# Issuing the first key unit's transfers from ScalarE instead of SyncE

**Trace summary.** One profiled execution on the slowest core, in us unless ns is written; L12 is line 12 of the kernel. 1 busy time (PEld: TensorE's weight loads), 2 busy tenths in 40 slices (PEclk: granted clock), 3 DMA queues, 4 the chain that ended last, 5 costly groups with the idle time before them and its releaser, 6 DMA issues.

```text
span 672.2 us, 7480 instructions; the slowest of 8 cores (667.7 to 672.2 us)
## 1 busy us (share of the span) xinstructions
PE 539.3 (80%) x2606; PEld 246.7 (37%) x2606; DVE 155.2 (23%) x268; ACT 130.3 (19%) x231; POOL 20.7 (3%) x31
## 2 busy tenths in 40 slices
PE   3999999999999999799998676665656666567675
PEld 2875677532357668233332122211112121112121
DVE  3697664735121110321111001001001000000000
ACT  5582343222122122222111011001001000000000
POOL 0100100200102000000000000000000000000000
PEclk9999999999999999799999899899999999998889
DMA  8999999999999999999999999999999999999996
GB/s 225 285 330 317 328 332 311 306 324 328 328 332 335 321 331 334 319 334 338 321 328 338 325 330 341 327 317 341 332 324 337 329 332 337 325 330 312 319 327 213
DMA packets 56900, 215.77 MB, mean 321 GB/s; under 512 B 3488, under 2 KB 3616, under 8 KB 56864
## 3 DMA queue, kind: packets, MB, share of 16 engines
q1 hardware_dynamic: 56720, 215.23, 97.6%
q10 hardware_dynamic: 144, 0.07, 0.1%
HBM read 214.76 MB, written 0.52 MB: 320 GB/s over the span
## 4 chain that ended last, share of the span: by engine, by line
DMA 41%; PE 37%; SPq 17%; issue 2%; DVE 2%; ACT 1%; DVEq 0%; ACTq 0%
DMA w_raw<-in_w_down 21%; SPq L526 16%; PE bank L1354 14%; DMA w_raw<-in_w_gate 10%; PE bank L1176 9%; DMA w_raw<-in_w_up 6%; DMA w_raw<-in_w_in 4%; PE bank L1437 2%; PE bank L1452 2%; PE bank L1381 2%; PE bank L1438 2%; PE bank L1439 2%; PE bank L1259 1%; PE bank L1320 1%; PE bank L1236 0%
## 5 line engine op out<-in xcount | busy, mean ns | idle before, releaser
L1354 PE MATMUL bank<-w_raw,fn 128*64 128x512 f32 x704 | 167.7, 612 | 59.7 <-DMA w_raw<-in_w_up 33.0
L1354 PE MATMUL bank<-w_raw,hid 128*64 128x512 f32 x344 | 87.7, 632 | 47.9 <-DMA w_raw<-in_w_down 47.8
L1354 PEld LDWEIGHTS bank<-w_raw,fn 128*64 128x64 f32 x704 | 51.7, 139 | 167.1 <-issue 166.8
L651 ACT ACTIVATE bottom<-bank 64x512 f32<-64x512 f32 x37 | 22.0, 594 | 319.6 <-PE bank L1354 319.6
L1354 PEld LDWEIGHTS bank<-w_raw,hid 128*64 128x64 f32 x344 | 25.8, 142 | 109.0 <-issue 108.9
L1176 PE MATMUL bank<-wh,xh 128*128 128x512 f32 x128 | 51.2, 409 | 12.4 <-ACT wh L618 10.6
L1354 PE MATMUL bank<-w_raw,own 128*64 128x512 f32 x256 | 59.3, 600 | 0.0
L1176 PE MATMUL bank<-w_lo,xh 128*128 128x512 f32 x128 | 49.7, 397 | 0.0
L1176 PE MATMUL bank<-wh,w_lo 128*128 128x512 f32 x128 | 49.1, 391 | 0.0
L889 DVE TENSOR_TENSOR u_nat<-bank,bottom 64x512 f32<-64x512 f32 x11 | 7.5, 683 | 108.5 <-ACT bottom L651 108.5
L1176 PEld LDWEIGHTS bank<-wh,xh 128*128 128x128 f32 x128 | 24.3, 192 | 21.3 <-issue 16.6
(11 more groups left out here) (155 smaller groups left out, 387.1 us busy)
## 6 DMA issues: line engine op xcount, KB each, us to landing
w_raw<-in_w_gate SPq DMA_DIRECT2D x44, 1024.0 KB, 23.0
w_raw<-in_w_up SPq DMA_DIRECT2D x44, 1024.0 KB, 22.5
w_raw<-in_w_down SPq DMA_DIRECT2D x43, 1024.0 KB, 12.6
w_raw<-in_w_in SPq DMA_DIRECT2D x39, 1024.0 KB, 17.7
w_raw<-in_w_out SPq DMA_DIRECT2D x16, 1024.0 KB, 21.0
w_raw<-in_w_v SPq DMA_DIRECT2D x8, 1024.0 KB, 22.4
w_raw<-in_x_rows SPq DMA_DIRECT2D x4, 1024.0 KB, 22.1
w_raw<-in_x_turned SPq DMA_DIRECT2D x3, 1024.0 KB, 20.8
```

Source lines behind the costliest of these rows:

```text
L651: act.activation(bottom[:, n % 2, :], bank[OWN:P, BANK[b], :], ACT.Copy).then_inc(s_bottom, 1)
L1354: ins = pe.matmul(bank[rows, BANK[b], :], operand[:, skip + k, 0:OWN], w[:, kk * NB:(kk + 1) * NB], start=k < 2 and (first if k == 0 else ...
```

**Starting point.**

| what | value |
|---|---|
| time, median of 3 runs | 673.94 us (672.85 to 674.38) |
| time of the profiled execution | 673.74 us |
| its span, slowest core (core 5) | 672.2 us |
| spans of the 8 cores | 667.7 to 672.2 us |
| PE busy | 539.3 us, 80% |
| DVE, ACT busy | 155.2 us, 130.3 us |
| queue q1 (SyncE's) | 215.23 MB, 97.6% of 16 engines' span |
| queue q10 (ScalarE's) | 144 packets, 0.07 MB, 0.1% |
| read from HBM | 214.76 MB, 320 GB/s over the span |

**Reference program.**

```python
xn = rms_norm(h_res, attn_norm_w[l])
proj = jnp.einsum('bsd,de->bse', xn, w_in[l])          # q, k, v, gate_b, gate_c, hc
q = rope(rms_norm(q, q_norm_w[l]), cos, sin)
k = rope(rms_norm(k, k_norm_w[l]), cos, sin)
attn = diff_attention(q, k, v, lam)                    # 8 heads, chunks of 64
attn = rms_norm(attn, subln_w[l], SUBLN_EPS) * (1.0 - lam_init)
conv = gate_b * causal_depthwise_conv(gate_c * hc, conv_w[l])
mixed = jnp.concatenate([attn.astype(conv.dtype), conv], axis=-1)
h_res = h_res + jnp.einsum('bse,ed->bsd', mixed, w_out[l])
fn = rms_norm(h_res, ffn_norm_w[l])
g = jnp.einsum('bsd,df->bsf', fn, w_gate[l])
u = jnp.einsum('bsd,df->bsf', fn, w_up[l])
h_res = h_res + jnp.einsum('bsf,fd->bsd', jax.nn.silu(g) * u, w_down[l])
```

**Change tried.** ScalarE issues the three transfers of K0.0, on its own queue: the first tile ahead of cols, the other two behind it. SyncE's first three transfers are those of T0 alone, and T1 is its fourth. Sizes, semaphores and destinations are the same.

```diff
-            t0, k0 = w_raw[place("T0")], w_raw[place("K0.0")]
-            x0, w0 = x_turned[0], w_in[WIN["K"]][0]
+            t0, x0 = w_raw[place("T0")], x_turned[0]
             for kk in range(2):
-                c = slice(kk * NB, (kk + 1) * NB)
+                c = slice(kk * SEQ, (kk + 1) * SEQ)
                 sp.dma_start(t0[:, c], x0[0][:, c]).then_inc(s_first[2 * kk], 16)
-                sp.dma_start(k0[:, c], w0[0][:, c]).then_inc(s_first[2 * kk + 1], 16)
             sp.dma_start(t0[:, 2 * SEQ:4 * SEQ], x0[1]).then_inc(s_first[4], 16)
-            sp.dma_start(k0[:, 2 * NB:4 * NB], w0[1]).then_inc(s_first[5], 16)
 ...
         @block.scalar
         def _(act):
+            k0, w0 = w_raw[place("K0.0")], w_in[WIN["K"]][0]
+            act.dma_start(k0[:, 0:NB], w0[0][:, 0:NB]).then_inc(s_first[1], 16)
             act.dma_start(cols[:, :], pack_a).then_inc(s_cols, 16)
+            act.dma_start(k0[:, NB:2 * NB], w0[0][:, NB:2 * NB]).then_inc(s_first[3], 16)
+            act.dma_start(k0[:, 2 * NB:4 * NB], w0[1]).then_inc(s_first[5], 16)
```

**Outcome.** New time over old: 1.0049, so close to no change.

The changed kernel takes 677.92 us (median of 4 runs, 677.65 to 678.45) against 673.94 us before. The ratio is 1.0049, 95% interval 1.0028 to 1.007: slower by half a per cent, and outside the range that was given. The profiled execution took 678.45 us; its slowest core, now core 3, has a span of 676.9 us.

A forecast was written before the change was run, and what follows sets the result against it. The prediction took the weight stream to bound the kernel: 673.94 us before, less 0.5 us of idle DMA time filled at the start, gave 673.4 us, range 671.8 to 675.1.

The forecast's parts named there:

- The two roughly meet, so TensorE begins about when it did: At the start: the key tile should land sooner and cols later, behind 256 KB, leaving TensorE's start about unchanged.
- The first products do not decide the end as long as the places come free in time: At TensorE's start: the first products, needing cols and the first key tile, do not set the end time; no term.
- The strongest way to the other side: Cols 1.5 us late on slower cores, TensorE late, stream inherits it: +1.2 us, 675.1 us; slower by over 0.2%: chance 0.18.
- The expected gain, 0.5 us: Between 2.5 and 7.5 us: earlier issues fill perhaps half of 0.9 us of idle DMA engine time, 0.5 us.
- ScalarE's three further issues cost nothing: At the start on ScalarE: three added issues, about 1.3 us, lie under its 4.54 us wait for cols, costing nothing.

**Why the prediction was wrong.**

**The main cause.** The change makes TensorE begin later, and the key passes hand that on to the weight stream; on the chip of the comparison a stretch of lower clock came on top. TensorE began at 10.8 us in the mean of the cores instead of 9.0, and the last product of the key passes started at 124.1 us instead of 123.0. SyncE waits for the places that those products free, and by 200 us the stream was 1.4 us behind that of the kernel before. That a late start alone does this was shown by holding TensorE back by a wait in the kernel before: 3.5 us later, with all transfers as they were, made the kernel 0.57% (3.8 us) slower, and by 200 us its stream was 3.8 us behind. Putting the small columns last, so that TensorE began 6.7 us later, made it 1.1% slower. The rest of the 4.0 us between the medians is not explained by the late start: in the profiled run the stream of the slowest core lost 4.2 us more between 200 and 350 us, and from 230 us on its granted clock was 0.82. It is not shown that the change brings this stretch.

**The step that failed: "The two roughly meet, so TensorE begins about when it did".** The prediction let the key tile land sooner and the columns later, in balance. The key tile did not land sooner on the chip of the comparison: 8.4 us in the mean against 8.1. Its transfer now runs beside that of the turned x tile instead of behind it, both are 256 KB, and they finish within 0.2 us of each other (8.2 and 8.4), so it was x that was pushed back, from 6.4 us. The columns, behind the key tile, came at 9.3 instead of 6.6. The sum is 0.2 us for the key tile, 0.9 from there to the columns, and 0.7 for the rounding of x: before, ScalarE rounded x while it waited for the key tile, now the two roundings follow each other behind the columns. That makes the 1.8 us by which TensorE begins later. On chips on which the kernel takes 670 us the key tile did land sooner with the change, at 7.9 us against 8.2 to 8.4, and TensorE still began 1.1 to 1.4 us later, since the columns came at 8.9 us instead of 5.7. The two do not meet, because the first product needs both, and what the columns lost is more than what the key tile won. The Trainium skill, "DMA: Bandwidth & Descriptors", "Queues, rings and completion order", says that a DMA engine takes packets in turn from the queues that have work for it; the landings 0.2 us apart agree with that.

**"The first products do not decide the end as long as the places come free in time"** had a condition that was not met. The share of 0.98 between 100 and 150 us before was already the mark of places that came late: between 80 and 150 us SyncE waited 40.1 us for key products on the slowest core. A profile whose chain ends in a wait for data, and whose stream takes 97.6% of the span, can still have a stage in which another engine sets the pace: between 100 and 150 us TensorE was busy for 49.18 of 50 us.

**The strongest way to the other side was the right mechanism.** It put late columns, a late TensorE and idle DMA engines from 100 to 150 us at 1.2 us, and that stretch lost 1.2 us (a mean share of 0.958 against 0.981). It was given too small a chance. Its 675.1 us was too low, for it left out the clock. In the profiled run four cores fell to a granted clock of 0.82 at 230 us, while TensorE was busy without a pause, and their DMA share from 250 to 300 us was 0.91 to 0.94, 3 to 4.5 us of 50. A core next to them whose clock held kept 1.00. All four runs of the changed kernel in the comparison had cores with a mean clock near 0.95, but in one of them the slowest core was one whose clock held. On a chip on which the kernel takes 670 us, 4 of 10 runs had such cores, and 5 of 21 of the kernel before beside them (7 of 57 in all), and there the change cost 0.36% in all and 2.0 us without such runs. With TensorE held back by a wait it was 1 run of 6, with the columns last 3 of 3. Whether the change brings these stretches, or the chip of the comparison did, is not settled; only their cost is shown, and that it depends on the moment: the same drop at 348 us left the DMA share at 1.00.

**The expected gain, 0.5 us, did not come.** The turned x unit behind the first was issued at 2.45 us instead of 3.87 and landed at 16.1 us in the mean as before; the stream moved 162 and 194 GB/s in the two stretches from 2.5 to 7.5 us in the mean of the cores, against 146 and 196, and by 12 us it had moved 2.55 MB against 2.54. An earlier issue did not win anything. That ScalarE's three further issues cost nothing was right: its table was loaded and its first activation done by about 4.5 us, long before the columns came.

**What stays open.** The split into parts does not add up cleanly. Moving the first key tile alone, with the columns just as late and TensorE 1.0 us late, cost 0.04% (-0.08 to 0.16%); moving the later two alone cost nothing (-0.09%); with all three moved but the columns first, TensorE began within 0.1 us of its old time, and the kernel was still 0.25% slower (0.08 to 0.43%). The whole change cost 0.36% (0.08 to 0.63%) there. Neither part alone has a loss that can be measured, the whole has, and the intervals overlap, so the share of each part is not resolved. By the bytes moved by 200 us the late start accounts for 1.4 to 1.6 us of the change. What the case with the columns first loses was not found, nor why the clock fell.

**What to carry to other kernels.**

Before moving a transfer to another queue, list what the first operation waits for and in which order it needs it: here a small transfer that gated everything came 2.6 us later behind a large one on its queue, and on two queues two large transfers finished together, so that the one that had been first came 1.7 us later. In a kernel bound by its stream, look for the stretches in which the DMA share is below 1 and another engine is busy throughout; if that engine has almost no pause up to there, its start can be on the path, as here, where the stretch lies 100 us behind the start.

**What the runs showed that was not expected.**

- The 64 KB of columns issued at 1.34 us landed as early (4.2 to 7.4 us) as those issued at 1.06 (4.0 to 7.6 us in a trace of the kernel before).
- The cores of one execution of the same program differ by up to 3.6 us in TensorE's start (7.7 to 11.3 us), and in that trace the slowest core was the one that began last.
- A granted clock of 0.82 from 230 us on cost 3 to 4.5 us of the stream; one of 0.82 from 348 us on left the DMA share at 1.00: TensorE then had idle time (47.89 busy of 55 us).
